# A recurrence spread over two tile periods, with one ring of eight PSUM banks

**Trace summary.** The page is one execution under the profiler, slowest core; times in us unless marked ns, Lnnn a source line. Parts: engine busy times, 40 slices in busy tenths (PEclk is TensorE's granted clock), DMA queues, the critical chain, the costliest instruction groups (busy, mean ns, idle before and its releaser), DMA issues.

```text
span 2901.5 us, 41044 instructions; the slowest of 8 cores (2892.8 to 2901.5 us)
## 1 busy us (share of the span) xinstructions
PE 2634.0 (91%) x14608; PEld 1253.8 (43%) x14608; DVE 1368.0 (47%) x2447; ACT 815.3 (28%) x1378; POOL 306.1 (11%) x466
## 2 busy tenths in 40 slices
PE   3999998875898999999999999988759989999997
PEld 1444443332454444444444444433425444444443
DVE  1442345566567453433353244355755664453426
ACT  2401015555444211011230101255454431101013
POOL 0000001222223000000000000011232220000000
PEclk8999999897999999999999999999879989999998
DMA  9131130021101621421212132000220135131203
GB/s 182 43 66 23 37 53 1 1 44 31 24 1 30 115 52 57 82 55 34 44 23 44 22 59 37 17 1 1 44 50 1 20 60 101 44 73 52 45 1 121
DMA packets 36598, 129.76 MB, mean 45 GB/s; under 512 B 8496, under 2 KB 8880, under 8 KB 28720
## 3 DMA queue, kind: packets, MB, share of 16 engines
q0 software_dynamic: 16640, 90.86, 17.8%
q1 hardware_dynamic: 19760, 36.27, 3.9%
HBM read 199.99 MB, written 17.98 MB: 75 GB/s over the span
## 4 chain that ended last, share of the span: by engine, by line
PE 81%; DVE 7%; ACT 5%; issue 4%; DMA 2%; POOL 1%; DVEq 0%; ACTq 0%; SPq 0%; POOLq 0%
PE ps L541 19%; PE ps L546 19%; PE ps L567 19%; PE ps L909 4%; PE ps L702 3%; PE ps L730 3%; PE ps L865 2%; DVE xn L1297 2%; PE ps L870 2%; DMA x<-xT 2%; PE ps L587 2%; PE ps L483 2%; PE ps L592 2%; PE ps L609 1%; ACT xn L941 1%
## 5 line engine op out<-in xcount | busy, mean ns | idle before, releaser
L541 PE MATMUL ps<-xn,r 128*128 128x512 bf16 (+1 forms) x3040 | 614.6, 346 | 9.7 <-DVE xn L1297 7.1
L546 PE MATMUL ps<-xn,r 128*128 128x512 bf16 (+1 forms) x3040 | 610.6, 344 | 0.0
L1320 DVE TENSOR_TENSOR f_h<-f_sg,ps 128x512 bf16<-128x512 f32 (+1 forms) x380 | 226.9, 598 | 810.0 <-PE ps L546 725.1
L983 ACT ACTIVATE f_sg<-ps 128x512 f32<-128x512 f32 (+1 forms) x380 | 199.2, 525 | 1260.7 <-PE ps L541 1143.5
L567 PE MATMUL ps<-f_h,f_r 128*128 128x512 bf16 (+1 forms) x3040 | 551.1, 344 | 1.6 <-DVE x L1339 0.9
L1339 DVE SCALAR_TENSOR_TENSOR x<-ps,x 128x512 f32<-128x512 f32 (+1 forms) x560 | 328.7, 600 | 213.0 <-PE ps L567 201.9
L541 PEld LDWEIGHTS ps<-xn,r 128*128 128x128 bf16 x3040 | 262.8, 99 | 300.2 <-issue 24.2
L546 PEld LDWEIGHTS ps<-xn,r 128*128 128x128 bf16 x3040 | 265.3, 98 | 289.1 <-issue 3.8
L567 PEld LDWEIGHTS ps<-f_h,f_r 128*128 128x128 bf16 x3040 | 261.0, 98 | 289.3 <-issue 2.6
L1297 DVE SCALAR_TENSOR_TENSOR xn<-x,vec,rs 128x512 bf16<-128x512 f32 (+1 forms) x240 | 143.8, 655 | 28.1 <-ACT rs L955 28.1
L702 PE MATMUL ps<-xn,r 128*128 128x512 bf16 (+1 forms) x640 | 128.9, 356 | 15.3 <-DVE h_vw L1567 9.5
(11 more groups left out here) (198 smaller groups left out, 2315.7 us busy)
## 6 DMA issues: line engine op xcount, KB each, us to landing
r<-wgu POOLq DMA_DIRECT2D x44, 1024.0 KB, 15.4
f_r<-wdn POOLq DMA_DIRECT2D x44, 512.0 KB, 9.0
x<-xT SPq DMA_DIRECT2D x4, 2048.0 KB, 17.2
r<-win POOLq DMA_DIRECT2D x8, 1024.0 KB, 12.5
s_F<-sCT SPq DMA_DIRECT2D x16, 512.0 KB, 8.5
oCT<-s_F SPq DMA_DIRECT2D x16, 512.0 KB, 2.6
yT<-x SPq DMA_DIRECT2D x4, 2048.0 KB, 8.4
r<-wlr POOLq DMA_DIRECT2D x4, 1024.0 KB, 12.9
```

The source lines that it names most:

```text
L541: i = pe.e.matmul(pg[:, 0:n], lhsT=wt[:, kc, jj * 128:(jj + 1) * 128], rhs=xn[:, kc, c0:c0 + n], start=(kc == 0), stop=(kc == NKC - 1))
L546: i = pe.e.matmul(pu[:, 0:n], lhsT=wt[:, kc, 256 + jj * 128:256 + (jj + 1) * 128], rhs=xn[:, kc, c0:c0 + n], start=(kc == 0), stop=(kc == ...
L983: act.e.activation(out=sg[u % 2][:, 0:n], in_=ps[(b0 + 2 * u) % 7][:, 0:n], func=AF.Silu).then_inc(act.done, act.tick("sg", l, f, g, u))
L1320: dve.e.tensor_tensor(out=hg[:, jl, c0:c0 + n], in0=sg[u % 2][:, 0:n], in1=ps[(b0 + 2 * u + 1) % 7][:, 0:n], op=ALU.mult).then_inc(dve.don ...
```

**Timings so far.**

| | us |
|---|---|
| time, median of 3 runs | 2900.31 (2899.2 to 2901.24) |
| profiled execution, its own time | 2902.53 |
| its span on the slowest core | 2901.5 (cores: 2892.8 to 2901.5) |
| TensorE matmul busy | 2634.0 (91%) |
| VectorE busy | 1368.0 (47%) |
| ScalarE busy | 815.3 (28%) |
| GpSimd busy | 306.1 (11%) |

**Task.**

```python
x = x + 0.5 * swiglu(rmsnorm(x, g_ff1), w_ff1_gate, w_ff1_up, w_ff1_down)
mix, new_st = mixer(rmsnorm(x, g_mix), W, l, st)
x = x + mix
x = x + 0.5 * swiglu(rmsnorm(x, g_ff2), w_ff2_gate, w_ff2_up, w_ff2_down)
```

```python
xc = conv_b + sum(xp[:, j:j + T] * cw[j] for j in range(4))    # causal convolution of xr
r = sigmoid(xb @ w_rg_a + b_rg_a); i = sigmoid(xb @ w_rg_x + b_rg_x)
log_a = -8.0 * r * softplus(-lru_lambda)
a = exp(log_a)
b_in = sqrt(-expm1(2.0 * log_a)) * (i * xc)
h_l = linear recurrence h[t] = a[t] * h[t-1] + b_in[t]
h_l = h_l * rsqrt(mean(h_l * h_l) + EPS) * g_lru_out
y_l = h_l * gelu(yg)
```

**Modification.** The loop of the tail now runs the recurrence of a tile over two periods: in period t the norm, projections and convolution of tile b = t - 1, and the gates, decay, scan, squares and output of tile g = t - 2. The squares of a tile's norm are taken in two halves at the end of its own period. All of the stage's PSUM uses take turns in one ring of eight banks, instead of four and four. The product of h with its gelu gate goes from VectorE to GpSimd, and so does the copy of the scan's carry, column block by column block. The slices of the convolution's output become a ring of six (`NXC`), which is what holds two tiles in flight; to make room, `rsl` shares the second buffer of the norm's roots and the scratch for DMA descriptors is halved. The recurrence of the third tile (q = NTL - 3), but for its projections and convolution, comes after the loop.

```diff
+NXC = 6
-DMA_SCRATCH = 8192
+DMA_SCRATCH = 4096
...
-    xc = SB("l_xc", [128, 4, 512])
+    xcr = SB("l_xc", [128, NXC, 512])
...
-    rsl = SB("l_rsl", [128, 512])
+    rsl = rs[1]
...
+    def xsl(t, cc):
+        return xcr[:, (4 * t + cc) % NXC, :] if t < NTL - 1 else xc4[:, cc, :]
...
     def turn(l, *use):
         if use not in turns[l]:
             turns[l].append(use)
-        return ps[4 + turns[l].index(use) % 4]
+        return ps[turns[l].index(use) % 8]
...
     def pe_tail(l):
         for t in range(NTL - 1):
+            b, g = t - 1, t - 2
             pe_tail_unit(l, t, 0)
-            if t > 0:
-                pe_norm((l, "mix"), t - 1)
+            if g >= 0:
+                for cc in range(4):
+                    pe_lru_gates(l, g, cc)
             pe_tail_unit(l, t, 1)
-            if t > 1:
-                pe_lru_norm(l, t - 2)
-            pe_tail_unit(l, t, 2)
-            if t > 0:
-                for cc in range(4):
-                    pe_lru_in(l, t - 1, cc)
-                pe_lru_gates(l, t - 1, 0)
-            for u in range(3, NTU):
+            if b >= 0:
+                pe_norm((l, "mix"), b)
+            for u in range(2, NTU):
                 pe_tail_unit(l, t, u)
-                if t > 0:
-                    pe_lru_gates(l, t - 1, u - 2)
             if t == NTL - 2:
                 for u in range(NTU):
                     pe_tail_unit(l, NTL - 1, u)
-            pe_tail_down(l, t)
-        pe_tail_down(l, NTL - 1)
-        pe_norm((l, "mix"), NTL - 2)
-        pe_lru_norm(l, NTL - 3)
-        pe_norm((l, "mix"), NTL - 1)
+            if b >= 0:
+                for cc in range(4):
+                    pe_lru_in(l, b, cc)
+            pe_tail_down(l, t, range(0, 2))
+            if g >= 0:
+                pe_lru_norm(l, g)
+            pe_tail_down(l, t, range(2, NKC))
+        q, r, e = NTL - 3, NTL - 2, NTL - 1
+        pe_tail_down(l, e, range(NKC))
+        for cc in range(4):
+            pe_lru_gates(l, q, cc)
+        pe_norm((l, "mix"), r)
+        pe_gate_rows(l, 0)
+        pe_norm((l, "mix"), e)
+        pe_qk(l, 0, 0)
+        for cc in range(4):
+            pe_lru_in(l, r, cc)
+        pe_lru_norm(l, q)
+        pe_qk(l, 0, 1)
+        for cc in range(4):
+            pe_lru_in(l, e, cc)
+        pe_qk(l, 0, 2)
+        for cc in range(4):
+            pe_lru_gates(l, r, cc)
+        for cc in range(4):
+            pe_lru_gates(l, e, cc)
+        pe_qk(l, 0, 3)
+        pe_lru_norm(l, r)
+        pe_lru_norm(l, e)
...
     def act_square(key, ti):
         elif f == "mix":
+            act.wait_ge(dve.done, dve.at("xt", l, ti, 3))
+            act.e.activation(out=xn[:, 0:4, c0:c0 + n], in_=x[:, 0:4, c0:c0 + n], func=AF.Square)...
             act.wait_ge(dve.done, dve.at("xt", l, ti, NKC - 1))
+            act.e.activation(out=xn[:, 4:8, c0:c0 + n], in_=x[:, 4:8, c0:c0 + n], func=AF.Square)...
...
     def act_tail(l):
         for t in range(NTL - 1):
+            b, g = t - 1, t - 2
+            act_tail_unit(l, t, 0)
+            if g >= 0:
+                act_lru_gates(l, g, 0)
+                act_lru_gates(l, g, 1)
+            act_tail_unit(l, t, 1)
+            if g >= 0:
+                act_lru_gates(l, g, 2)
+                act_lru_gates(l, g, 3)
+            act_tail_unit(l, t, 2)
+            if b >= 0:
+                act_root((l, "mix"), b)
+            if g >= 0:
+                act_lru_decay(l, g, 0)
+                act_lru_decay(l, g, 1)
             for u in range(3, NTU):
                 act_tail_unit(l, t, u)
...
+            for cc in range(4):
+                if g >= 0 and cc < 2:
+                    act_lru_decay(l, g, cc + 2)
+                if b >= 0:
+                    act_lru_copy(l, b, cc)
+            if b >= 0:
                 for cc in range(4):
+                    act_lru_gelu(l, b, cc)
+            if g >= 0:
+                act_lru_root(l, g)
+            act_square((l, "mix"), t)
...
-    def dve_gate_out(l, t, cc):
-        dve.e.tensor_tensor(out=xo, in0=xo, in1=glb(t, cc), op=ALU.mult)...
-    def dve_carry(l, t):
-        dve.e.tensor_copy(out=hcar, in_=xc[:, :, TILES[t][1] - 1])...
+    def pool_carry(l, t, cc):
+        pool.e.tensor_copy(out=hcar[:, cc:cc + 1], in_=xsl(t, cc)[:, n - 1:n])...
+    def pool_gate_out(l, t, cc):
+        pool.e.tensor_tensor(out=xo, in0=xo, in1=glb(t, cc), op=ALU.mult)...
```

More of the change, by code:

```diff
@@ L382, in _emit, with in_prelude @@
     turns3 = [[], []]
-    turns4 = [[], []]
+    def in_prelude(use):
+        return use[0] in ("q", "k", "ef") and use[1] == 0
     def turn3(l, *use):
+        if in_prelude(use):
+            return turn(l, *use)
         if use not in turns3[l]:
@@ L442, in turn, with freed, last_freed @@
             turns[l].append(use)
-        return ps[4 + turns[l].index(use) % 4]
+        return ps[turns[l].index(use) % 8]
+    def freed(l, kind, t, j=0):
+        if kind == "gate":
+            return act.done, act.at("sgt", l, t, j)
+        if kind == "up":
+            return dve.done, dve.at("ht", l, t, j)
+        if kind == "down":
+            return dve.done, dve.at("xt", l, t, j)
+        if kind == "px":
+            return act.done, act.at("xes" if t == NTL - 1 else "xet", l, t, j)
+        if kind == "nmm":
+            return act.done, act.at("nln", (l, "mix"), t)
+        if kind == "rln":
+            return act.done, act.at("rln", l, t)
+        if kind == "ti":
+            return dve.done, dve.at("gx", l, t, j)
+        if kind == "ef":
+            return act.done, act.at("ef", l, t)
+        if kind == "k":
+            return dve.done, dve.at("k", l, t, j)
+        return act.done, act.at(kind, l, t, j)
     def bank_freed(l, *use):
-        k = turns[l].index(use) - 4
+        k = turns[l].index(use) - 8
         if k < 0:
             return dve.done, dve.at("x+", l, 0, 2, NTL * NKC - 1)
[L450 to L457, removed]
+        return freed(l, *turns[l][k])
+    def last_freed(l, bank):
+        k = max([i for i in range(len(turns[l])) if i % 8 == bank], default=-1)
+        return freed(l, *turns[l][k]) if k >= 0 else (dve.done, dve.at("x+", l, 0, 2, NTL * NKC - 1))
     def norm_bank(key, ti):
@@ L596, in pe_tail_unit, with pe_tail_down @@
             pe.note("used8", w_gu(l, 0, jp))
-    def pe_tail_down(l, t):
+    def pe_tail_down(l, t, ms):
         n = TILES[t][1]
[L601 to L605, removed]
+        if 0 in ms:
+            for jp in TAIL:
+                pe.wait_ge(*r4_has(w_dn(l, 0, jp)))
+        for m in ms:
+            pt = turn(l, "down", t, m)
+            pe.wait_ge(*bank_freed(l, "down", t, m))
             for u in range(NTU):
@@ new lines, in act_tail @@
+            if b >= 0:
+                for cc in range(4):
+                    act_lru_gelu(l, b, cc)
+            if g >= 0:
+                act_lru_root(l, g)
+            act_square((l, "mix"), t)
+        q, r, e = NTL - 3, NTL - 2, NTL - 1
+        act_square((l, "mix"), e)
+        for cc in range(4):
+            act_lru_gates(l, q, cc)
+        act_root((l, "mix"), r)
+        for cc in range(2):
+            act_lru_decay(l, q, cc)
+        act_root((l, "mix"), e)
+        act_heads_first(l)
@@ L1039, in act_tail @@
+        act_lru_decay(l, q, 2)
+        act_lru_copy(l, r, 0)
+        act_lru_decay(l, q, 3)
+        act_q(l, 0, 0)
+        act_lru_copy(l, r, 1)
+        act_lru_root(l, q)
+        for cc in range(2, 4):
+            act_lru_copy(l, r, cc)
         for cc in range(4):
-            act_lru_gates(l, NTL - 2, cc)
-            if cc == 1:
-                act_q(l, 0, 0)
+            act_lru_gelu(l, r, cc)
+        act_q(l, 0, 1)
         act.wait_ge(d_xes.done, 16 * (l + 1))
         for cc in range(4):
-            act_lru_copy(l, NTL - 1, cc)
@@ L1046, in act_tail @@
[L1046 to L1052, removed]
+            act_lru_copy(l, e, cc)
+            act_lru_gelu(l, e, cc)
         act_q(l, 0, 2)
         for cc in range(4):
-            act_lru_decay(l, NTL - 1, cc)
-        act_lru_root(l, NTL - 2)
+            act_lru_gates(l, r, cc)
+        for cc in range(4):
+            act_lru_gates(l, e, cc)
@@ L1409, in dve_tail @@
                     dve_tail_unit(l, NTL - 1, u)
-            for m in range(4):
-                dve_tail_down(l, t, m)
-            if r >= 0:
-                dve_scan(l, r, 0)
-            for m in range(4, 6):
-                dve_tail_down(l, t, m)
-            if r >= 0:
-                dve_scan(l, r, 1)
-            for m in range(6, NKC):
-                dve_tail_down(l, t, m)
+            if b >= 0:
+                dve_conv(l, b, 0)
+            if g >= 0:
+                dve_scan(l, g, 2)
+            if b >= 0:
+                dve_conv(l, b, 1)
+            if g >= 0:
+                dve_scan(l, g, 3)
+            elif b >= 0:
+                dve_conv(l, b, 2)
+            dve_tail_down(l, t, 0)
+            if g < 0 and b >= 0:
+                dve_conv(l, b, 3)
```

(93 more changed lines are left out.)

291 lines of the change are left out of this document (122 added, 169 removed).

**Effect.**

| | before | changed |
|---|---|---|
| time, median | 2900.77 us (2899.2 to 2902.76, 4 runs) | 2876.39 us (2876.02 to 2876.41, 3 runs) |
| profiled execution, its own time | 2902.53 us | 2876.36 us |
| its span on the slowest core | 2901.5 us | 2875.2 us (cores: 2870.1 to 2875.2) |
| granted TensorE clock, mean of that core | 0.956 | 0.954 |

What follows compares the result with a forecast made beforehand. TensorE sets the pace of the tile-by-tile stage, with 49 us per layer lost to stops and slow matmuls; 42 won, less 8 in the passage and 4 of clock, leaves 30, 60 in all: 2840 us, range 2808 to 2882.

Steps and rivals of the forecast that it cites:

- 60 had been forecast, 30 per layer: Whole kernel: 42 us won per layer, less 8 in the passage and 4 of clock, giving 2840 us.
- That stops and slow matmuls were the price, and would go: Tile-by-tile stage: TensorE's stops and slow matmuls lose about 11, 18 and 20 us in three tiles, 49 us per layer.
- Eight shared banks cover the remaining lag. I expect 42: Tile-by-tile stage: with the new order and eight shared PSUM banks, 42 of the 49 us per layer are won.
- both fit into 50: Tile-by-tile stage: VectorE and ScalarE, busy 39 and 35 us per tile, fit into a tile of 50 us.
- I put the loss at 8 us: Passage to the first chunk: the third tile's recurrence falls there, ScalarE gets some 15 us more; loss 8 us per layer.
- VectorE rid of the gate products: Passage: VectorE no longer does the gate products, set against ScalarE's some 15 us more; no separate size given.
- The bank wait that the forecast saw in this passage: Passage before the change: TensorE already waits 16.1 us for a tanh.
- The clock, 4 us lost per layer, called a guess: Tile-by-tile stage: a denser stage may lose granted clock, 4 us per layer.
- The rival that the forecast named: Passage's serial chain lengthened, next convolution's buffers delayed: 35 us lost per passage, 25 won per stage, 2920 us; slower 0.09.

**Why the prediction was right in direction and wrong in size.**

The change spreads the recurrence of a tile over two tile periods, so that TensorE finds work while ScalarE, VectorE and GpSimd compute. It took 24.4 us off 2900.8 (ratio 0.9915, 0.9896 to 0.9935); 60 had been forecast, 30 per layer. **The main cause of the outcome: in layer 0 the tile-by-tile loop gave 30.3 us, and the passage from it to the first mLSTM chunk took 18.2 back, since the third tile's recurrence now ends there; with that work cut and the queues reordered the passage came down from 113.4 to 100.0 us.** The net of 12.1, with 13.5 in layer 1, is 25.6 of the 26.3 us between the two profiled executions.

*That stops and slow matmuls were the price, and would go: right.* The forecast took 49 us of three tile periods of the loop as loss (11, 18 and 20), by setting each beside its matmuls at the pace of back-to-back ones. (By that measure the first of them comes to 9, not 11: 225 matmuls at 1.73 us for eight are 48.7 of 57.9 us.) That period gave 11.3 us, of which some 1.7 are gate products that moved out of it, and then had 46.36 us of TensorE in 46.62. The waits for the sum of the squares and for the normalised tile went from the loop, and the granted clock went from 0.92 to 0.97 in the next period and from 0.91 to 0.95 in the one after.

*"Eight shared banks cover the remaining lag. I expect 42": this step failed.* The three periods gave 11.3, 11.4 and 7.4, in all 30, and TensorE was still idle for 14.3 us of them. Eight projections fill the eight banks, and a down product waits until a gelu has read one of them: 4.10 us in the second of the three and 2.34 in the last. A further 3.37 us go to a gate product that waits for the bank of a silu, which stands on ScalarE behind the second half of the squares. These three waits for a bank are 9.8 of the 14.3 us. A ring covers a lag only if those that free its banks are early in their own queues, and here the gelus stand behind decays and copies, the last of which waited 5.47 us for a convolution on VectorE. The forecast compared busy times ("both fit into 50") and not when in the period each engine comes to the instruction that frees a bank.

*"I put the loss at 8 us" for the passage: this step failed the most.* It was 18.2 us, 95.2 to 113.4. Its reason failed too: it was given as some 15 us more of ScalarE, with VectorE rid of the gate products. ScalarE did have 13.0 us more, but VectorE had 8.9 more as well and GpSimd 20.4. And with the third tile's four decays cut to 16 columns, which took 6.5 us of ScalarE away, the passage took 113.2 us on the slowest core, 1.1 less on the mean of the eight (2.1 in layer 1), and the kernel 2877.2. The bank wait that the forecast saw in this passage, 16.1 us for a tanh, did not grow: it went, and others took its place. What the runs show of the 18.2:

- 5.1 us are order. The gelus that free the shared banks stood on ScalarE behind the third tile's root, which waited 10.24 us, and behind copies that GpSimd released only after four gate products. With those products spread as in the loop the kernel took 2871.2 us and the wait for a bank fell from 9.95 to 4.54 us; with the gelus ahead of the root as well 2866.4 to 2867.8. With the other orders too (the fourth tile's norm and the weight loads earlier, the first query and key products later) the passage was 108.3 us and the kernel 2865.2. Only moving the fourth tile's norm ahead of the third's gates and asking for the weights earlier changed nothing (2876.2 and 2877.4), since the wait for the bank came later and ended as late as before.
- About 9 us are the third tile's own work on ScalarE, VectorE and GpSimd. With it cut to 16 columns in the kernel of all those orders, the passage went from 108.3 to 99.4 us on the mean of the eight cores (107.2 to 98.1 in layer 1), and the kernel took 2848.1. Cut in the changed kernel's own order it was worth 7.4 us on the slowest core and 10.1 on the mean, and the kernel took 2858.6.
- About 4 us are not accounted for by a run (4.3 on the mean, 4.8 on the slowest core; 2.5 in layer 1). Two candidates are not told apart. The third tile's eight gate products of TensorE stay in the passage in all these runs, and took 3.2 us in the changed kernel (616.35 to 619.54). And VectorE and GpSimd slow each other: with the gate products back on VectorE the passage was 4.2 us shorter, in layer 1 1.8. That run keeps GpSimd out of the third tile's products too, so it overlaps with the two shares above.

*VectorE rid of the gate products: a gain, but a small one.* With them back on VectorE the kernel took 2880.5 and 2880.7 us, 4.2 more than the changed one. The two loops took 4.7 and 3.5 us more and the two passages 4.2 and 1.8 less (means over four cores), a net of 2.2; where the other 2 us lie stays open.

*The clock, 4 us lost per layer, called a guess: wrong.* The mean granted clock went from 0.956 to 0.954 on the profiled core, as the loop rose and the passage, with longer idle times, fell from 0.75 to 0.69. A stage denser in matmuls was granted more clock, not less.

The rival that the forecast named, a chain of ScalarE, VectorE and GpSimd in the passage that the third tile's work lengthens while gate products on GpSimd hold up the next convolution, came near to what the runs show, at half its price: 18 us against 35 per passage. Of its parts the work measured about 9 us and the place of GpSimd's products 3.0; its 25 us won per loop were 30.3.

**What to carry to other kernels.**

Work that is deferred out of a saturated stage has to be priced where it lands: list the queue of each engine there, and find the instruction that frees the next buffer. The sum of busy time alone is a poor guide, and its place in the queue counts: 6.5 us of ScalarE taken away per passage gave 1 to 2 us on the mean and nothing of the kernel's time, and the same instructions in another order 11 us of the kernel. A ring of buffers shared by two stages ties the fast one to the latest reader of the slow one, so move the releasing instructions forward first.

**What the runs showed of the hardware.**

A short VectorE instruction can take four times as long beside a GpSimd product, and a long one 1.8 times. The timeline of VectorE late in the changed kernel's passage (start, us, line, operands):

```profile
713.61 1.04 DVE L1815 TENSOR_TENSOR l_xc<-l_xc,l_h0s 128x64 f32<-128x64 f32 x1
714.76 1.01 DVE L1818 TENSOR_TENSOR l_xc<-l_xc 128x64 f32<-128x64 f32 x1
715.87 1.01 DVE L1815 TENSOR_TENSOR l_xc<-l_xc 128x64 f32<-128x64 f32 x1
716.98 0.23 DVE L1818 TENSOR_TENSOR l_xc<-l_xc 128x64 f32<-128x64 f32 x1
```

and that of GpSimd over the same time, with the four products of the third tile earlier:

```profile
654.29 5.83 POOL L1977 TENSOR_TENSOR l_xc<-l_xc,m_yl 128x512 f32<-128x512 f32 x4
660.06 0.65 POOL L1929 COPY l_car<-l_xet 128x3 f32<-128x3 f32 x1
...
712.31 4.49 POOL L1977 TENSOR_TENSOR l_xc<-l_xc,t_h 128x512 f32<-128x512 f32 x4
```

While GpSimd's products ran (712.31 to 716.80), each step of 64 columns took 1.0 us, about one GpSimd product (4.49 / 4 = 1.12); the first one behind them took 0.23. "SBUF — State Buffer" of the Trainium skill, section "SBUF: two separate sides", says that VectorE and GpSimd share a pair of ports under an exclusive lock that is held for a whole instruction, also for a VectorE operation with two inputs in SBUF beside a GpSimd one that reads SBUF, as here; by that rule a short step costs as long as the product that it waits out, and the trace agrees: 1.0 against 0.23 us. Long ones lose too, as VectorE's timelines of the outputs show, changed kernel first:

```profile
656.53 4.80 DVE L1827 SCALAR_TENSOR_TENSOR m_yl<-l_xc,vec,rs 128x512 bf16<-128x512 f32 x4 [0.88 <-ACT rs L1320]
```

```profile
720.31 2.80 DVE L1783 TENSOR_TENSOR l_xc<-l_xc,t_h 128x512 f32<-128x512 f32 x4
...
730.04 2.73 DVE L1789 SCALAR_TENSOR_TENSOR m_yl<-l_xc,vec,l_rsl 128x512 bf16<-128x512 f32 x4
```

Four outputs took 4.80 us beside GpSimd's products and 2.73 in the kernel before, and GpSimd's own four took 5.83 us beside them and 4.49 later, beside the short steps. The four gate products of a tile had taken VectorE 2.80 us (4.07 where GpSimd was taking squares), so on GpSimd they took 1.6 to 2.1 times the shorter of these, and part of it fell on VectorE all the same.
